# Three attention stages of a two-block transformer kernel: copies ahead of exponents, fill work on a fixed step, transposes a step later

### What is the reference?

```python
# latent attention (first stack, layer 1)
kv = (rmsnorm(c_kv, kv_lora_norm) @ w_ukv).reshape(B, L, 8, 128 + 128)
k_nope = rmsnorm(k_nope, k_norm[:128])
q = split_norm((rmsnorm(c_q, q_lora_norm) @ w_uq).reshape(B, L, 8, 192), q_norm)
o = block_softmax_attention(q, concat([kc, k]), concat([vc, v]))   # softmax(q k / sqrt(192)) v
out = o.reshape(B, L, 1024) @ w_out
# mixer (second stack, each layer)
qa, ka, va, qb, kb, vb, qc, kc, vc, qi, ki, wi, gates = split(rmsnorm_2(x, norm_mix) @ w_in)
o_a = chunk_band_attention(qa, ka, va, rel_bias_a)
lam = exp(sum(lv[0] * lv[1])) - exp(sum(lv[2] * lv[3])) + lam_init
o_b = diff_attention(rope(qb), rope(kb), vb, lam, lam_init, subln_b)
o_c = dsa_attention(rope(qc), rope(kc), vc, rope(qi), rope(ki), wi, topk)   # 128 best keys of a row
# cross attention (second stack, each layer)
x = x + memory_cross_attention(rmsnorm_2(x, norm_cross), mem_n, w_q_x, w_kv_x, w_o_x)
```

### What does the change do?

Latent attention: ScalarE copies the transposed probabilities of the item before first and does the exponents of the step behind them; the logarithm and the exponent of a norm are separate units, the second behind the copy; the squares of the first heads run two norms ahead; the output tiles are dealt over steps 13 to 16, with the last one after the steps.

Mixer: exactly two parts in each of 16 steps; the 17th step takes two value tiles. ScalarE's casts go behind the exponents, VectorE's splits one step later, and a step with a split has no selection round ahead of its norm. The exponents of lambda follow the first value tile, and what VectorE does with them follows the fourth.

Cross attention: transposes at a lag of two steps and values at a lag of three, the norm one step after the maximum; the value projection starts ahead of the steps; two meetings of all engines are replaced by waits on the tiles themselves.

The diff, cut to its core (the second and the third mixer stage both call the new functions; the copy of a part and its cast become two functions):

```diff
-        def pair_attention(name, items, P_, PT, small, s_banks, t_banks, o_banks, pv_lag):
+        def pair_attention(name, items, P_, PT, small, s_banks, t_banks, o_banks, t_lag, pv_lag):
...
+            pt_count = pv_lag - t_lag + 1
+
             def turned(i):
                 n = items[i]["keys"]
-                return PT[:, i % pv_lag, 0:2 * n].rearrange("p (e n) -> p e n", e=2)
+                return PT[:, i % pt_count, 0:2 * n].rearrange("p (e n) -> p e n", e=2)
...
-            return {"scores_pe": at_step(scores_pe, 0), "trans_pe": at_step(trans_pe, 1), "pv_pe": at_step(pv_pe, pv_lag),
-                    "exp_act": at_step(exp_act, 0), "pt_act": at_step(pt_act, 1), "o_act": at_step(o_act, pv_lag),
-                    "max_dve": at_step(smax_dve, 0), "norm_dve": at_step(norm_dve_, 0), "steps": N + pv_lag}
+            return {"scores_pe": at_step(scores_pe, 0), "trans_pe": at_step(trans_pe, t_lag), "pv_pe": at_step(pv_pe, pv_lag),
+                    "exp_act": at_step(exp_act, 0), "pt_act": at_step(pt_act, t_lag), "o_act": at_step(o_act, pv_lag),
+                    "max_dve": at_step(smax_dve, 0), "norm_dve": at_step(norm_dve_, t_lag - 1), "steps": N + pv_lag}
...
+        def lmean_ln_act(key):
+            (key, src, sq, dst, mean, gains, shifts, r), after_ms, after_r = LN[key]
+            k, n = r.shape
             if after_r:
                 nc.scalar.wait_ge(dve_done, at(("scaled", after_r, len(LN[after_r][0][1]) - 1)))
-            rstd_act([item], 0)
+            nc.scalar.wait_ge(pe_done, at(("ms", key)))
+            nc.scalar.activation(r, bank_of(("ms", key))[0:k, 0:n], ACT.Ln, bias=eps[0:k, :]).then_inc(
+                act_done, mark("act", ("ln", key), ("free", ("ms", key))))
+
+        def lmean_exp_act(key):
+            r = LN[key][0][7]
+            nc.scalar.wait_ge(act_done, at(("ln", key)))
+            nc.scalar.activation(r, r, ACT.Exp, scale=-0.5).then_inc(act_done, mark("act", ("rstd", key)))
...
+            u += [("sq", key) for key in normed[:2]]
+            for i, key in enumerate(normed):
+                u += beside[i:i + 1]
+                u += [("sq", later) for later in normed[i + 2:i + 3]]
+                u.append(("mean", key))
                 if key == ("qp", 0):
                     u.append(("rot", 1))
-            return u + [("uv", 4), ("uv", 5), ("rot", 0)]
+            return u + [("uv", 3), ("uv", 4), ("uv", 5), ("rot", 0)]
...
-            outs = {13: [[0], [1], [2]], 14: [[3], [4], [5]], 15: [[6], [7], []]}.get(s, [[], [], []])
+            outs = {13: [[0], [1], [2]], 14: [[3], [4], []], 15: [[], [5], []], 16: [[], [6], []]}.get(s, [[], [], []])
             return 3, [[("out", n) for n in slot] for slot in outs]
+
+        def turn_bank(i, e, c):
+
+            return 6 + c if (i, e) == (11, 1) else 4 + c
...
+            unit_pe(3, ("out", 7))
 
         def latent_act():
             for unit in latent_first_units():
                 unit_act(0, unit)
+                unit_late_act(unit)
             for s in range(MLA_N + 1):
                 g, slots = latent_slots(s)
-                for unit in slots[0]:
-                    unit_act(g, unit)
+                for e in range(2):
+                    for unit in slots[e]:
+                        unit_act(g, unit)
+                    if s:
+                        mpt_act(s - 1, e)
+                    for unit in slots[e]:
+                        unit_late_act(unit)
                 if s < MLA_N:
                     mexp_act(s)
-                if s:
-                    mpt_act(s - 1, 0)
-                for unit in slots[1]:
-                    unit_act(g, unit)
-                if s:
-                    mpt_act(s - 1, 1)
                 for unit in slots[2]:
                     unit_act(g, unit)
+                    unit_late_act(unit)
                 if s:
                     mo_act(s - 1)
...
+                for unit in slots[0]:
+                    if unit[0] == "uv":
+                        unit_dve(g, unit)
                 if s < MLA_N:
                     mmax_dve(s)
                 for unit in slots[0]:
+                    if unit[0] != "uv":
+                        unit_dve(g, unit)
+                for unit in slots[1]:
                     unit_dve(g, unit)
                 if s < MLA_N:
                     mnorm_dve(s)
-                for unit in slots[1] + slots[2]:
+                for unit in slots[2]:
                     unit_dve(g, unit)
+            unit_dve(3, ("out", 7))
...
-            lambda_act(l)
             for i, t in V_TILES:
                 v_act(l, 0, i, t)
+                if (i, t) == V_TILES[0]:
+                    lambda_act(l)
...
+        def step_parts(l, b, s):
+
+            return qk_parts(l, b)[2 * s:2 * s + 2]
+
+        def pair_steps_pe(l, b, nxt):
+
+            att = mix_att[l, b]
             for s in range(att["steps"]):
+                parts = step_parts(l, nxt, s)
                 att["scores_pe"](s)
-                for part in fill[s][:1]:
+                for part in parts[:1]:
                     qk_pe(part)
+                if not parts:
+                    v_pe(l, nxt, 0, 0)
                 att["trans_pe"](s)
-                for part in fill[s][1:]:
+                for part in parts[1:]:
                     qk_pe(part)
+                if not parts:
+                    v_pe(l, nxt, 0, 1)
                 att["pv_pe"](s)
-            for i, t in V_TILES:
-                v_pe(l, 2, i, t)
-
-        def second_act(l):
-            att = mix_att[l, 0]
-            fill = shares(qk_parts(l, 2), att["steps"])
+            for i, t in V_TILES[2:]:
+                v_pe(l, nxt, i, t)
+
+        def pair_steps_act(l, b, nxt):
+
+            att = mix_att[l, b]
             for s in range(att["steps"]):
-                for part in fill[s][:1]:
-                    qk_act(part)
+                parts = step_parts(l, nxt, s)
+                for part in parts[:1]:
+                    qk_copy_act(part)
                 att["pt_act"](s)
                 att["exp_act"](s)
-                for part in fill[s][1:]:
-                    qk_act(part)
+                for part in parts:
+                    qk_split_act(part)
+                for part in parts[1:]:
+                    qk_copy_act(part)
                 att["o_act"](s)
             for i, t in V_TILES:
-                v_act(l, 2, i, t)
-
-        def second_dve(l):
-            att = mix_att[l, 0]
-            fill = shares(qk_parts(l, 2), att["steps"])
-            rounds = shares(TOPK_STEPS[FIRST_ROUNDS:], att["steps"])
+                v_act(l, nxt, i, t)
+
+        def pair_steps_dve(l, b, nxt, rounds):
+
+            att = mix_att[l, b]
             for s in range(att["steps"]):
                 att["max_dve"](s)
-                for qt, r in rounds[s][:1]:
-                    topk_dve(l, qt, r)
-                for part in fill[s]:
+                split = [part for part in (step_parts(l, nxt, s - 1) if s else []) if part[5] == 0 and part[4] % 2 == 0]
+                for part in split:
                     qk_dve(part)
+                if not split:
+                    for qt, r in rounds[s][:1]:
+                        topk_dve(l, qt, r)
                 att["norm_dve"](s)
-                for qt, r in rounds[s][1:]:
+                for qt, r in rounds[s][0 if split else 1:]:
                     topk_dve(l, qt, r)
             for i, t in V_TILES:
-                v_dve(l, 2, i, t)
+                v_dve(l, nxt, i, t)
                 if t % 2:
-                    half_rope(l, 2 + 2 * i + t // 2)
+                    half_rope(l, (2 if nxt == 2 else 6) + 2 * i + t // 2)
...
-            return pair_attention(("mix", l, b), its, PAIR_P, PAIR_T, BSM, [(0, 1)], (2, 3), (4, 5), 1)
+            return pair_attention(("mix", l, b), its, PAIR_P, PAIR_T, BSM, [(0, 1)], (2, 3), (4, 5), 1, 1)
...
-            return pair_attention(("cross", l), its, XP, XPT, XS, [(0, 1), (6, 7)], (2, 3), (4, 5), 2)
+                                    qk_made=[("xks", l, hp), ("xqs", l, hp)] if qt == 0 else [], v_made=None))
+            return pair_attention(("cross", l), its, XP, XPT, XS, [(0, 1), (6, 7)], (2, 3), (4, 5), 2, 3)
...
         def cross_steps_pe(l):
             att = cross_att[l]
+            xv_pe(l, 0)
             for s in range(att["steps"]):
                 att["scores_pe"](s)
-                if s < 2:
-                    xv_pe(l, s)
-                if s == 2:
+                if s == 0:
+                    xv_pe(l, 1)
+                if s == 3:
                     nc.tensor.wait_ge(act_done, at(("XV", l)))
                 att["trans_pe"](s)
                 att["pv_pe"](s)
 
         def cross_steps_act(l):
             att = cross_att[l]
+            xv_act(l, 0)
             for s in range(att["steps"]):
+                att["pt_act"](s)
                 att["exp_act"](s)
-                if s < 2:
-                    xv_act(l, s)
```

(83 more changed lines are left out.)

16 lines of the change are left out of this document (7 added, 9 removed).

### Where does the old version spend its time?

How to read it: one execution, slowest core, us unless ns; L and a number is a source line. 1 busy time by engine, 2 the same in 40 slices (tenths; PEclk the granted TensorE clock), 3 DMA queues, 4 the chain that set the end, 5 groups by cost and what they waited for, 6 DMA issues and landing times.

```text
span 3912.4 us, 48733 instructions
## 1 busy us (share of the span) xinstructions
PE 3755.3 (96%) x19696; PEld 2926.7 (75%) x19696; DVE 2063.1 (53%) x3222; ACT 1441.0 (37%) x2373; POOL 87.0 (2%) x135
## 2 busy tenths in 40 slices
PE   7999999999998899999999999999999999999999
PEld 6787888888755557887767677688876666867887
DVE  4554555554633336556886544544478765345444
ACT  4333332222344333334344443422234445433222
POOL 0000000000000000001000000000010000000000
PEclk9999999999999999999999999999999999999999
DMA  6331533423110013333232032233232212323331
GB/s 211 104 98 47 160 109 100 135 81 119 50 46 22 17 57 100 97 97 102 86 95 76 28 113 93 75 105 97 88 109 79 87 54 83 107 70 95 96 97 57
DMA packets 395692, 346.16 MB, mean 88 GB/s; under 512 B 12048, under 2 KB 357648, under 8 KB 395344
## 3 DMA queue, kind: packets, MB, share of 16 engines
q1 hardware_dynamic: 388512, 321.71, 27.0%
q0 software_dynamic: 6960, 21.34, 2.0%
HBM read 330.96 MB, written 2.10 MB: 85 GB/s over the span
## 4 chain that ended last, share of the span: by engine, by line
PE 82%; DVE 10%; ACT 5%; issue 2%; DMA 1%; POOL 0%; ACTq 0%; DVEq 0%; POOLq 0%
PE ps L456 53%; PE ps L467 4%; PE ps L469 4%; PE ps L468 4%; DVE WL L418 2%; ACT WH L410 1%; PE ps L2532 1%; PE ps L2510 1%; PE ps L805 1%; PE ps L2119 1%; PE ps L2132 1%; DVE arena_m L2777 1%; PE ps L689 1%; PE ps L3215 1%; PE ps L3216 1%
## 5 line engine op out<-in xcount | busy, mean ns | idle before, releaser
L418 DVE TENSOR_TENSOR WL<-ring,WH 128x2048 fp32r<-128x2048 f32 (+4 forms) x245 | 498.1, 2033 | 356.9 <-ACT WH L410 356.4
L410 ACT CAST WH<-ring 128x2048 fp32r<-128x2048 f32 (+4 forms) x245 | 415.4, 1696 | 432.5 <-PE ps L456 319.1
L456 PE MATMUL ps<-MH,WH 128*128 128x512 f32 x976 | 381.6, 391 | 10.3 <-DVE WL L418 10.3
L456 PE MATMUL ps<-ML,WH 128*128 128x512 f32 x976 | 381.2, 391 | 0.0
L456 PE MATMUL ps<-MH,WL 128*128 128x512 f32 x976 | 380.9, 390 | 0.0
L456 PE MATMUL ps<-IH,WH 128*128 128x512 f32 (+1 forms) x892 | 330.5, 371 | 7.6 <-DVE modv L838 3.2
L456 PE MATMUL ps<-IL,WH 128*128 128x512 f32 (+1 forms) x892 | 327.1, 367 | 0.0
L456 PE MATMUL ps<-IH,WL 128*128 128x512 f32 (+1 forms) x892 | 326.3, 366 | 0.0
L467 PE MATMUL ps<-MH,WH 128*128 128x512 f32 x768 | 322.9, 420 | 0.0
L469 PE MATMUL ps<-MH,WL 128*128 128x512 f32 x768 | 302.7, 394 | 0.0
L468 PE MATMUL ps<-ML,WH 128*128 128x512 f32 x768 | 301.6, 393 | 0.0
(11 more groups left out here) (348 smaller groups left out, 6934.7 us busy)
## 6 DMA issues: line engine op xcount, KB each, us to landing
ring<-in_w_in SPq DMA_DIRECT2D x62, 1024.0 KB, 5.1
ring<-in_w_ada SPq DMA_DIRECT2D x48, 1024.0 KB, 8.0
ring<-in_ffn_w_up SPq DMA_DIRECT2D x88, 512.0 KB, 5.0
ring<-in_w_gu SPq DMA_DIRECT2D x88, 512.0 KB, 5.0
ring<-in_ffn_w_down SPq DMA_DIRECT2D x28, 768.0 KB, 4.8
ring<-in_w_down SPq DMA_DIRECT2D x28, 768.0 KB, 4.3
ring<-in_gla_w_in SPq DMA_DIRECT2D x24, 512.0 KB, 4.0
arena_m<-arena_m POOLq DMA_DIRECT2D x72, 128.0 KB, 2.8
```

The lines of the kernel that those rows point to most:

```text
L410: nc.scalar.copy(split_slot(key, WH), raw_slot(key)).then_inc(act_done, mark("act", ("rounded", k)))
L418: nc.vector.tensor_tensor(split_slot(key, WL), raw_slot(key), split_slot(key, WH).bitcast(F32), ALU.subtract).then_inc(dve_done, mark("dve ...
L456: m = nc.tensor.matmul(out, l, r, start=(i == 0), stop=(i == len(pairs) - 1))
```

### What were the times without the change?

| what | before |
|---|---|
| time, median of 3 runs | 3913.64 us |
| the profiled execution's own time, and its span | 3914.16 us, 3912.4 us |
| TensorE busy | 3755.3 us, 96% |
| VectorE busy | 2063.1 us, 53% |
| ScalarE busy | 1441.0 us, 37% |
| TensorE busy, latent stage, 1060 to 1410 us | 318.11 of 350 us |
| TensorE busy, second and third mixer steps, layer 0, 1930 to 2180 us | 237.54 of 250 us |
| TensorE busy, cross attention, layer 0, 2440 to 2490 us | 43.21 of 50 us |

### What happened to the run time?

New time over old: 0.9843, so faster.

The changed kernel took 3854.94 us (median of 4 runs, 3850.74 to 3856.01) against 3913.58 us, a ratio of 0.9843 with a 95% interval of 0.983 to 0.9855: 58.6 us faster. The forecast was 3876 us, 38 us faster, with a range down to 3860 us. The profiled execution took 3855.14 us.

A forecast was written before the change was run, and what follows sets the result against it. TensorE was taken to bound the kernel, busy for 96% of the span. Savings of 16 + 16 + 6 = 38 us from 3913.6 us gave about 3876 us, 8 times in 10 between 3860 and 3896.

The forecast's parts named there:

- the three places: Where TensorE waits: latent attention, mixer attention and cross attention, counted as 16, 16 and 6 us removed.
- The step that failed: Whole kernel: no matmul added or removed, TensorE busy 96% of the span, so only its waits can be taken out.
- Latent attention: 16 us forecast: Latent attention: copies first, exponents fall under the value product; 16 of 21.8 us of transpose and mean-matmul waits removed.
- Mixer: 16 us forecast: Mixer: one of selection round and split left per step between maximum and norm, last step filled; 16 of 21 us removed.
- the two named waits: Mixer: transposes wait 16.4 us for normalized probabilities, last products 4.6 us for a copy.
- Cross attention: 6 us forecast: Cross attention: two-step lag decouples TensorE, but ScalarE's work nears the old step; 6 us, removed barriers included, of 9.7 us waits.
- The rival: Latent scores wait 2 us in 15 steps, 30 us; late splits cancel mixer gain; near 3925 us; slower over 0.2%: 0.04.

### Why was the prediction wrong in size?

The direction and the three places were right, the size was not: 38 us were forecast, 58.6 us measured, and the time of 3854.9 us lies below the range's 3860 us.

**The main cause.** In all three attentions TensorE, the engine that bounds the kernel, lost more than half of its waits: its idle time in these stages fell from 76.8 to 35.9 us, in the whole span from 157.1 to 115.3 us, by 41.8 us. Beside that its busy time fell by 17.3 us for the same 19,696 matmul records, 10.3 us because less of it ran at 1.2 GHz (59.8 us before, 39.2 us after); the other 7.0 us go with 110 interruptions instead of 152. Together this is 59.1 us of span between the two profiles, against 58.6 us between the medians.

**The step that failed: the busy time taken as fixed.** The prediction added up shares of idle rows, held that no matmul is added or removed, and so put the change of TensorE's busy time at nothing; it fell by 17.3 us. The idle part was nearly right, 38 us counted and 41.8 us found, in part by luck: the rows that it named went almost whole, and others came in exchange. But a row of idle time is not all that a wait costs. With the squares of the latent stage's first units put back right ahead of their means, eight waits returned, at a clock of 1.00 with and without them, and the stage grew by 7.78 us: 5.86 us idle and 1.92 us busy, 0.24 us of busy time to each wait. A matmul that follows another at once begins before the other has ended in the record (by 0.07 us in TensorE's rows of the cross attention below); one that has to wait does not. The Trainium skill, page "TensorE: Matmul & The Clock Gate", section "Step-by-step: what each phase is for", says that the drain of a matmul overlaps the fill of the next and that a single one cannot hide it; the trace agrees in the latent stage, with 0.23 us for each wait that went there, and shows under 0.1 us for each in the mixer and the cross attention.

**The clock.** The 10.3 us lie in the changed stages: some 3.3 us in the latent stage, 3.9 us in the mixer and 3.2 us in the cross attention. In the cross attention with the old lags (transposes one step, values two steps after the scores), four stages were profiled (two before, two with the lags alone put back), and two of them had 6.8 us at 1.2 GHz; with the new lags ten stages in five profiles had none. With the old lags and TensorE kept busy ahead of its waits by matmuls that nobody uses, both stages stayed at 2.4 GHz. There a projection's matmuls took 0.45 us each, against 0.88 us at 1.2 GHz. The same page of the Trainium skill, section "What's actually happening", says that the gate follows how busy the engine has been recently; these rows agree. Where such a stretch falls varies: before it was in layer 1, with the old lags put back in layer 0. In the mixer of the kernel before, TensorE was at 1.2 GHz for 3.4 us at four of the five waits of 2.0 us of the transposes.

**Latent attention: 16 us forecast, 23.5 us measured.** The mechanism was right: with the old order of exponents and copies put back, the transposes and the value products wait 12.0 and 7.5 us for the copies, and the steps take 14.9 us more. The next scores hardly wait for the exponents: such waits have 0.7 us in the changed kernel. What grew is a wait that the prediction had not named, 10.1 us for VectorE's value copies in place of 1.5 us; with the old order it is 1.5 us again. Idle time fell by 15.0 us, so the 16 us were right for the rows, but by luck: 16 of 21.8 us were counted, all 21.8 us went, and 8.6 us came in new. The other 8.5 us are busy time, 3.3 us of it the clock's.

**Mixer: 16 us forecast, 21.6 us measured, by a reason that was only half right.** Idle time fell by 17.0 us and busy time by 4.6 us, 3.9 us of it the clock's. The prediction put the gain down to VectorE's split and selection round, of which a step would keep one. With both put back ahead of the norm, and the parts still dealt over 16 steps, the kernel took 3853.5 us, no more than the changed kernel (3854.9 us), and 3.1 of the 16.4 us of waits returned. With 17 steps and the splits a step later it took 3848.2 us, with 1.1 us of waits. Either part of the change is enough to take these waits out, with lambda's later place kept in both.

How the dealing does it is seen in the timeline of the kernel before, at the transposes that begin 2.01 us late:

```profile
1952.41 0.39 ACT L2174 ACTIVATE arena_m<-arena_m 128x128 f32<-128x128 f32 x1
1952.80 1.89 ACT L410 CAST WH<-ring 128x2048 fp32r<-128x2048 f32 x1
1954.72 2.29 DVE L418 TENSOR_TENSOR WL<-ring,WH 128x2048 fp32r<-128x2048 f32 x1 [2.80 <-ACT WH L410]
1957.12 0.48 DVE L2164 TENSOR_SCALAR arena_m<-arena_m 128x128 f32<-128x128 f32 x2
1957.65 0.44 PE L2119 MATMUL ps<-mats,arena_m 128*128 128x128 f32 x2 [2.01 <-DVE arena_m L2164]
```

The part that brings the split stands second in its step there, so ScalarE's cast (1.89 us) begins only behind the exponents, and VectorE begins the split when the cast has ended, with the norm behind it. Sixteen steps put each such part first, ahead of the exponents; the later split finds its cast done in either dealing. Four of the twelve waits are of this kind, one in the second and one in the third mixer stage of each layer, 8.0 of the 16.4 us. The other eight stand behind a split too, but there the part stands first already; for two of them, 0.78 and 0.63 us long, the cast had been done for 2 us when the split began, so VectorE's own list held the norm, as the prediction had it. Why these go with 16 steps as well was not followed.

The 16 us are near the 17.0 us of idle time by luck again: all 21.0 us of the two named waits went, and 5.6 us came in new, where the scores of the third stage wait 3.4 us in each layer for VectorE to empty their banks. That new wait is the price of the new dealing, which also moves two value tiles into the last step: it is there in all six profiles with 16 steps, each time with TensorE at 1.2 GHz for 3.4 or 6.8 us. With 17 steps and the later splits it shrinks to 1.1 us in layer 0 and is gone in layer 1, TensorE stays at 2.4 GHz there, and the kernel, at 3848.2 us, is the fastest of those measured.

How much of the 21.6 us is lambda's later place no run isolated, but the timeline of the kernel before shows a wait that it takes away:

```profile
1911.42 0.20 ACT L3059 ACTIVATE arena_m<-arena_m 128x2 f32<-128x2 f32 x1 [7.48 <-DVE arena_m L3051]
1911.53 1.89 ACT L410 CAST WH<-ring 128x2048 fp32r<-128x2048 f32 x1
1913.45 2.29 DVE L418 TENSOR_TENSOR WL<-ring,WH 128x2048 fp32r<-128x2048 f32 x1 [1.45 <-ACT WH L410]
```

and in TensorE's waits:

```profile
PE ps L467 <- DVE WL L418: 3.6, 2, 2.0
```

ScalarE stands 7.48 us idle for lambda's sums, the cast of the next weight and its split come behind, and TensorE's matmul at 1915.80 us waits 1.61 us for them; in layer 1 it waits 1.97 us and is at 1.2 GHz for 3.4 us there. Both waits are gone in the changed kernel and in both runs that put a part of the mixer's change back, which keep lambda's later place.

**Cross attention: 6 us forecast, 12.7 us measured.** Idle time fell by 8.9 us and busy time by 3.8 us, 3.2 us of it the clock's. The prediction held that ScalarE's work for a step, added up, comes close to the old step of 2.56 us, so that little could be gained. The changed kernel's ScalarE in one step, timeline:

```profile
2431.08 0.59 ACT L2185 COPY stage_b<-ps 128x512 f32<-128x512 f32 x1 [0.21 <-PE ps L2121]
2431.56 0.48 ACT L2176 ACTIVATE stage_b<-ps,stage_b 128x256 f32<-128x256 f32 x1
2431.93 0.20 ACT L2176 ACTIVATION_READ_ACCUMULATOR stage_b<-ps,stage_b 128x1 f32 x1
2432.02 0.48 ACT L2176 ACTIVATE stage_b<-ps,stage_b 128x256 f32<-128x256 f32 x1
2432.38 0.21 ACT L2176 ACTIVATION_READ_ACCUMULATOR stage_b<-ps,stage_b 128x1 f32 x1
2432.47 0.27 ACT L2190 COPY stage_b<-ps 128x128 f32<-128x128 f32 x1
```

The six durations add up to 2.23 us, but each begins before the one ahead of it has ended: from 2431.08 to the end of the last, 2432.74, are 1.66 us. The scores of two steps, in TensorE's timeline of the same kernel:

```profile
2433.37 0.70 PE L456 MATMUL ps<-stage_b 64*128 64x256 f32 x4
2434.00 0.66 PE L2121 MATMUL ps<-mats,stage_b 128*128 128x128 f32 x4
2434.59 0.66 PE L2134 MATMUL ps<-stage_b 128*64 128x128 f32 x8
2435.17 0.70 PE L456 MATMUL ps<-stage_b 64*128 64x256 f32 x4
```

A step takes 2435.17 - 2433.37 = 1.80 us, and TensorE does not wait in it; before it took 2.56 us. With the old lags alone put back a step took 2.56 us again and the two stages 12.6 us more.

**The rival** that ends slower, near 3925 us, did not come about. It held that late exponents hold up the next scores by 30 us, and that later splits make the weights late; added up, its own terms (30 us more, 16 and 6 us less) give 3921.6 us. The scores wait 0.7 us for the exponents, and the wait of the mixer's projections for a split, 3.6 us before, has no row in the changed kernel.

### What carries over to other kernels?

When an engine bounds a kernel, the price of a short wait on it is its idle row plus the overlap that the wait breaks, and on TensorE perhaps a stretch at half the clock; here 41.8 us of rows were worth 59 us. How long an engine is taken by a step is read from the distance between starts, not from the sum of durations: on ScalarE 2.23 us of durations took 1.66 us. And where a change does two things against the same wait, put each back alone before crediting either: in the mixer each of the two was enough, and one of them brought a wait of its own.

### What did the runs show of the hardware that was not expected?

In the cross attention with the old lags no wait of TensorE is longer than 1.5 us, and most are 0.7 us; still, in two of four profiled stages it fell to 1.2 GHz for 6.8 us, and with the waits filled by matmuls that nobody uses it stayed at 2.4 GHz in the two stages profiled. One layer's stage then took 1.49 us less with more work in it; over both layers nothing was gained. At the wait of 3.3 to 4.1 us that the new dealing brings into the mixer TensorE was at 1.2 GHz in all twelve places that were profiled. On ScalarE a copy of 128x512 took 0.59 us, but the exponent behind it began 0.48 us after the copy's start.
